# A two-layer hybrid decoder step: final states in other banks, the samples' end reordered, two transposes and one softmax shift moved

**Trace summary.** One profiled execution on the slowest core, in us unless ns is written; L12 is line 12 of the kernel. 1 busy time (PEld: TensorE's weight loads), 2 busy tenths in 40 slices (PEclk: granted clock), 3 DMA queues, 4 the chain that ended last, 5 costly groups with the idle time before them and its releaser, 6 DMA issues.

```text
span 1260.4 us, 33149 instructions
## 1 busy us (share of the span) xinstructions
PE 1213.2 (96%) x12636; PEld 1013.9 (80%) x12636; DVE 626.9 (50%) x1835; ACT 448.5 (36%) x1425; POOL 240.9 (19%) x442
## 2 busy tenths in 40 slices
PE   6999999998999999999999999999999999999896
PEld 5887777777979898877888867777788898989685
DVE  2263015445677777762122611255456677777512
ACT  1232124225455555550013211242444555555200
POOL 1110033000033333301111100411002333332010
PEclk9999899999999999998999998999998999999899
DMA  6674343335555556223457643325255555553242
GB/s 215 192 217 156 119 132 117 83 97 168 186 186 186 186 186 203 102 103 97 144 200 202 211 150 135 108 70 152 59 164 177 184 186 187 189 183 128 80 138 85
DMA packets 93828, 191.03 MB, mean 152 GB/s; under 512 B 17067, under 2 KB 52948, under 8 KB 89702
## 3 DMA queue, kind: packets, MB, share of 16 engines
q1 hardware_dynamic: 63430, 108.67, 26.5%
q0 software_dynamic: 25632, 71.85, 18.1%
q10 hardware_dynamic: 4608, 8.39, 1.8%
HBM read 174.93 MB, written 13.93 MB: 150 GB/s over the span
## 4 chain that ended last, share of the span: by engine, by line
PE 59%; issue 18%; POOLq 8%; DMA 3%; DVE 3%; POOL 3%; SPq 3%; ACT 2%; DVEq 0%; ACTq 0%; PEldq 0%
PE ps L613 23%; PE ps L1087 10%; POOLq L554 6%; PE ps L720 5%; PE ps L820 2%; PE ps L828 2%; PE ps L648 2%; DMA ring<-in_weights 1%; POOL kr L559 1%; PE ps L866 1%; POOLq L575 1%; SPq L351 1%; PE ps L640 1%; SPq L344 1%; POOL states L549 1%
## 5 line engine op out<-in xcount | busy, mean ns | idle before, releaser
L720 PE MATMUL ps<-scr,ring 32*128 32x256 f32 (+1 forms) x4096 | 462.7, 381 | 7.5 <-ACT QR L1153 5.0
L720 PE MATMUL ps<-wk,ring 32*128 32x260 f32 (+1 forms) x2048 | 458.6, 380 | 0.0
L720 PE MATMUL ps<-xc,ring 32*128 32x260 f32 (+1 forms) x2048 | 457.5, 381 | 0.0
L720 PEld LDWEIGHTS ps<-scr,ring 32*128 32x128 f32 x4096 | 407.1, 186 | 24.2 <-ACT QR L1153 6.1
L720 PEld LDWEIGHTS ps<-wk,ring 32*128 32x128 f32 x2048 | 375.1, 187 | 14.0 <-issue 10.3
L720 PEld LDWEIGHTS ps<-xc,ring 32*128 32x128 f32 x2048 | 374.4, 186 | 4.0
L613 PE MATMUL ps<-uT,ring 128*128 128x264 f32 (+1 forms) x1344 | 312.5, 394 | 6.5 <-ACT pt L1237 3.6
L613 PEld LDWEIGHTS ps<-uT,ring 128*128 128x128 f32 (+1 forms) x1344 | 247.2, 191 | 59.8 <-issue 15.2
L511 POOL DMA_DIRECT2D ring<-in_weights x122 | 65.3, 536 | 549.8 <-PE ps L613 325.7
L559 POOL DMA_DIRECT2D kr<-in_krope x256 | 135.0, 529 | 87.5 <-issue 74.6
L1087 PE MATMUL ps<-pt,ring 128*128 128x264 f32 x512 | 120.1, 399 | 3.6 <-DVEq L1947 3.6
(11 more groups left out here) (342 smaller groups left out, 1329.7 us busy)
## 6 DMA issues: line engine op xcount, KB each, us to landing
ring<-in_weights POOLq DMA_DIRECT2D x120, 512.0 KB, 4.2
lat<-in_lat SPq DMA_DIRECT2D x192, 128.0 KB, 3.7
rows<-rowscr SPq DMA_DIRECT2D x16, 1024.0 KB, 5.8
lat<-in_weights SPq DMA_DIRECT2D x8, 1024.0 KB, 5.0
kr<-in_krope POOLq DMA_DIRECT2D x256, 32.0 KB, 2.2
uT<-in_memk SPq DMA_DIRECT2D x16, 512.0 KB, 5.7
uT<-in_memv SPq DMA_DIRECT2D x16, 512.0 KB, 4.4
pt<-in_lat SPq DMA_DIRECT2D x64, 128.0 KB, 4.0
```

Of the source, the lines that this page charges most:

```text
L720: last = mm(ps[:, key_bank(b, n % TILES), 0:width], latT[p][rows_, w].rearrange("p g b -> p (g b)"), wkw[w][rows_, first:first + width], s ...
```

**Timings so far.**

| what | value |
|---|---|
| median of three runs | 1257.01 us |
| the profiled execution | 1262.08 us, span 1260.4 us |
| TensorE matmul busy | 1213.2 us (96%) |
| VectorE, ScalarE, GpSimd busy | 626.9, 448.5, 240.9 us |
| granted TensorE clock, mean | 0.977 |
| 276 to 292 us, last steps of layer 1's recurrence | TensorE busy 13.86 of 16.00 us |
| 297 to 304 us, start of its samples | TensorE busy 5.76 of 7.00 us |
| 335 to 366 us, sample 1 | TensorE busy 28.66 of 31.00 us |
| 552 to 570 us, end of its samples | TensorE busy 13.41 of 18.00 us, granted clock 0.86 |
| 570 to 632 us, its output tiles | TensorE busy 61.77 of 62.00 us, granted clock 0.96 |

**Task.**

```python
def mixer_layer(lp, x, ...):
    proj = rms_norm(x, lp['norm_g']) @ lp['w_in']
    ...
    ya, ssm_h = ssd_scan(xa, dt, a, ba, ca, h0)                    # A: state space, final state is an output
    ya = rms_norm((ya + d_skip * xa) * silu(z_a), lp['ssd_norm_g'])
    hb, ml_c, ml_n, ml_m = mlstm_scan(q_m, k_m, v_m, log_i, log_f, ...)   # B: C and n are outputs
    yb = rms_norm(sigmoid(o_raw) * hb, lp['ml_norm_g']) * silu(z_b)
    ...
    k_nope = rms_norm(einsum('bkr,rhd->bkhd', all_lat, lp['w_uk']), lp['kn_nope_g'])
    s = (einsum(q_nope, k_nope) + einsum(q_rope, all_kr)) * scale          # C: latent attention
    yc = einsum(einsum(softmax(s), all_lat), w_uv) * silu(z_c)
    ...
    yd = einsum(softmax(einsum(xq, mem_k) * X_HEAD_DIM ** -0.5), mem_v) * silu(z_d)   # D: memory
    return x + concatenate([ya, yb, yc, yd], axis=-1) @ lp['w_out'], new_state
```

**Change tried.** It moves the final states to banks 1, 6 and 5, each with its own signal and copy, the copies ahead of a table load of ScalarE. Steps 7 and 8 take the two transposes. One more cross-partition maximum, whose result nothing reads, is put ahead of the samples on GpSimd. In sample 1 the shift follows pair 6, the exponentials start at tile 16, the sum follows pair 11 and the context is at step 57. The roots of group B come in two parts, its product with the gate moves into sample 7, and the last denominators' sums go behind the last context and a quarter of output tile 0. The first halves of output tiles 0 and 1 are done ahead of the context's last product.

```diff
-TURN_AHEAD = {9: 0, 10: 1}
+TURN_AHEAD = {7: 0, 8: 1}
+SHIFT_AT, EXPS_AT, SUM_AT = (4, 6), (14, 16), (10, 11)      # index 1 is sample 1
+ZERO_AT, CONTEXT_AT, FIRST_CONTEXT_AT = 30, 54, 57
+MIX_ML_AT = (7, 3)
...
@@ GpSimd, ahead of the samples
+                nc.gpsimd.partition_all_reduce(sm[:, 0, 32:40], ones[:, 0:8], P, bass.bass_isa.ReduceOp.max)
                 decay(0)
@@ TensorE, keys
+                    if w == 0 and n in (1, 5):
+                        pe.wait_ge(*fin_out(l, 1 if n == 1 else 3))
@@ TensorE, final states (before: banks 0, 1, 2 and one signal)
                 pe.wait_ge(*weighted(l, 1))
+                ... vw x ktok into ps[:, 1]; last.then_inc(fin_mm.sem, 1)
+                pe.wait_ge(*st_out(l, 6))
+                ... xw x btok into ps[:, 6]; last.then_inc(fin_mm.sem, 1)
                 pe.wait_ge(*ry_out(l, 8))
+                ... cols x ktok into ps[0:1, 5]; last.then_inc(fin_mm.sem, 1)
...
-                pe.wait_ge(*fin_out(l, 1))
                 samples(l)
                 context(l, NB - 2, 0)
                 sums(l, 8, 0, ...)
-                pe.wait_ge(*k_sq(l, TILES * NB))
-                sums(l, 9, 2, [[(P, nsq_last[1][:, h, :])] for h in range(4)])
                 pe.wait_ge(*mx_in(l, NB))
...
                 mm(ps[0:8, 6, P:2 * P], sm[:, 1, 0:8], ident, start=True, stop=True).then_inc(mx_t.sem, 1)
+                ml_sums(0)      # two of the four sums of group B's norm
                 pe.wait_ge(*mx_d(l, 1))
                 mm(ps[:, 6, 256:264], ones[0:8, :], sm[0:8, 0, 48:56], start=True, stop=True).then_inc(mx_b.sem, 1)
+                ml_sums(2)
                 context(l, NB - 1, 1, final=True)
-                pe.wait_ge(*p_sum(l, 1))
-                mm(ps[:, 6, 64:128], ones, psums...).then_inc(den_mm.sem, 1)
+                pe.wait_ge(*n_out(l, 9))
+                out_tile(0, 0, 0, 4)
+                pe.wait_ge(*p_sum(l, 1))
+                mm(ps[:, 6, 64:128], ones, psums...).then_inc(den_mm.sem, 1)
                 by_feature(l)
                 pe.wait_ge(*mixed(l, 1))
-                out_tile(0, 0, 0, MIX_EARLY)
+                out_tile(0, 0, 4, MIX_EARLY)
+                out_tile(1, 1, 0, MIX_EARLY)
                 pe.wait_ge(*cr_out(l, 1))
...
                 out_tile(0, 0, MIX_EARLY)
-                for m in range(1, OUT_TILES):
+                out_tile(1, 1, MIX_EARLY)
+                for m in range(2, OUT_TILES):
@@ ScalarE, before the samples
+                three copies ps[:, 1], ps[:, 6], ps[0:1, 5] -> A1[:, 1024:2560], each behind its fin_mm
                 nc.scalar.preload_act_table_set(LN_EXP)
-                act.wait_ge(*fin_mm(l, 1))
-                fn(A1[:, 0:1024], ps[:, 0:2, :], ACT.Copy)
-                fn(A1[0:1, 1024:1536], ps[0:1, 2, :], ACT.Copy).then_inc(fin_out.sem, 1)
@@ ScalarE, end of the samples
                 root(nrs[:, 0:2, :], ps[:, 0:2, 0:T]).then_inc(n_rs.sem, 1)
+                act.wait_ge(*ml_ss(l, 1))
+                root(nrs_ml[:, 0:2], ps[:, 2:4, 0:T]).then_inc(ml_rs.sem, 1)
                 exps(l, NB - 1, 1, 0)
+                act.wait_ge(*ml_ss(l, 2))
+                root(nrs_ml[:, 2:4], ps[:, 4:6, 0:T]).then_inc(ml_rs.sem, 1)
                 save_states(l, NB - 1, 1)
-                act.wait_ge(*n_ss(l, 10))
-                root(nrs_ml, ps[:, 2:6, 0:T]).then_inc(n_rs.sem, 1)
@@ VectorE, sample 7
+                tt(pt[:, Z + 4:Z + 8, 0:SEQ], pt[:, Z + 4:Z + 8, 0:SEQ], xc[:, 8:12, 0:SEQ], ALU.mult)   # pair 3
@@ VectorE, end of the samples (mix_ml(first): pt[Z+4+c] *= col * nrs_ml for two c)
                 softmax_shift(l, NB - 1, 1)
-                softmax_sum(l, NB - 1).then_inc(p_sum.sem, 1)
                 ... four products with nrs, then n_out
+                mix_ml(0)
+                softmax_sum(l, NB - 1).then_inc(p_sum.sem, 1)
+                mix_ml(2).then_inc(mixed.sem, 1)
                 dve.wait_ge(*cx_mm(l, NB))
                 copy(ctxr, ps[:, 7, 128:512]).then_inc(cx_out.sem, 1)
-                dve.wait_ge(*n_rs(l, 10))
-                for c in range(4):
-                    stt(xc[:, 8 + c, :], xc[:, 8 + c, :], col(C_ML + c), nrs_ml[:, c, :], ALU.mult, ALU.mult)
-                dve.drain()
-                tt(pt[:, Z + 4:Z + 8, :], pt[:, Z + 4:Z + 8, :], xc[:, 8:12, :], ALU.mult)
-                dve.drain().then_inc(mixed.sem, 1)
```

More of the change, by code:

```diff
@@ L116 @@
 ENTRIES = TILES + 2
-ZERO_AT, CONTEXT_AT = 30, 54
+ZERO_AT, CONTEXT_AT, FIRST_CONTEXT_AT = 30, 54, 57
+SHIFT_AT, EXPS_AT, SUM_AT = (4, 6), (14, 16), (10, 11)
 WIDE = 520
-TURN_AHEAD = {9: 0, 10: 1}
+TURN_AHEAD = {7: 0, 8: 1}
 TURN_START = {1: (0, 2), 3: (0, 3), 9: (1, 0), 12: (1, 1), 15: (1, 2)}
@@ L286, in build @@
         n_in = sig("norm_in", 5)
-        n_sq, n_ss, n_rs, n_out = (sig(f"norm_{x}", NORMS) for x in ("squares", "sums", "rstd", "out"))
+        n_sq, n_out = (sig(f"norm_{x}", NORMS) for x in ("squares", "out"))
+        n_ss, n_rs = (sig(f"norm_{x}", NORMS - 1) for x in ("sums", "rstd"))
+        ml_ss, ml_rs = sig("ml_norm_sums", 2), sig("ml_norm_rstd", 2)
         mv_out, lv_mm, lv_out = sig("memv_out"), sig("latv_mm"), sig("latv_out")
@@ L298, in build @@
         ry_out, em_out = sig("rec_out", 8), sig("rec_emm", 4)
-        fin_mm, fin_out, fin_saved = sig("fin_mm"), sig("fin_out"), sig("fin_saved", 48)
+        fin_mm, fin_out, fin_saved = sig("fin_mm", 3), sig("fin_out", 3), sig("fin_saved", 48)
         rows_saved = sig("rows_saved", 64)
@@ L474, in _ @@
                 load_rows(l, 0)
[L475 to L478, removed]
+                sp.wait_ge(*fin_out(l, 3))
+                sp.dma_start(one("o_ssm", l), A1[:, 1536:2048]).then_inc(fin_saved.sem, 16)
+                sp.dma_start(one("o_C", l), A1[:, 1024:1536]).then_inc(fin_saved.sem, 16)
+                sp.dma_start(one("o_n", l), A1[0:1, 2048:2560]).then_inc(fin_saved.sem, 16)
                 sp.wait_ge(*fin_saved(l, 48))
@@ L776, in samples @@
                         no_context(l)
-                    if at == CONTEXT_AT and 0 < b < NB - 1:
+                    if 0 < b < NB - 1 and at == (FIRST_CONTEXT_AT if b == 1 else CONTEXT_AT):
                         context(l, b - 1, 1 - u)
@@ L1034, in _ @@
                 pe.wait_ge(*weighted(l, 1))
+                for h in range(HEADS):
+                    for m in range(2):
+                        last = mm(ps[:, 1, h * P:(h + 1) * P], vw[:, m, h * P:(h + 1) * P], ktok[:, m, h * P:(h + 1) * P],
+                                  start=m == 0, stop=m == 1)
+                last.then_inc(fin_mm.sem, 1)
+                pe.wait_ge(*st_out(l, 6))
                 for q in range(4):
                     for m in range(2):
[L1037 to L1042, removed]
+                        last = mm(ps[:, 6, q * P:(q + 1) * P], xw[:, m, q * P:(q + 1) * P], btok[:, m, (q // 2) * P:(q // 2 + 1) * P],
+                                  start=m == 0, stop=m == 1)
+                last.then_inc(fin_mm.sem, 1)
                 pe.wait_ge(*ry_out(l, 8))
@@ L1045, in _ @@
                     for m in range(2):
-                        last = mm(ps[0:1, 2, h * P:(h + 1) * P], cols[:, m, 28 + h:29 + h], ktok[:, m, h * P:(h + 1) * P],
+                        last = mm(ps[0:1, 5, h * P:(h + 1) * P], cols[:, m, 28 + h:29 + h], ktok[:, m, h * P:(h + 1) * P],
                                   start=m == 0, stop=m == 1)
@@ L1057, in _, with ml_sums @@
                 sums(l, 8, 0, [[(P, nsq_last[0][:, 2 * i + j, :]) for j in range(2)] for i in range(2)])
+                def ml_sums(first):
+                    pe.wait_ge(*n_sq(l, 10))
+                    pe.wait_ge(*k_sq(l, TILES * NB))
+                    for h in range(first, first + 2):
+                        last = mm(ps[:, 2 + h, 0:T], ones, nsq_last[1][:, h, :], start=True, stop=True)
+                    last.then_inc(ml_ss.sem, 1)
+                pe.wait_ge(*mx_in(l, NB))
                 pe.wait_ge(*k_sq(l, TILES * NB))
-                sums(l, 9, 2, [[(P, nsq_last[1][:, h, :])] for h in range(4)])
-                pe.wait_ge(*mx_in(l, NB))
                 for i in range(4):
@@ L1065, in _ @@
                 mm(ps[0:8, 6, P:2 * P], sm[:, 1, 0:8], ident, start=True, stop=True).then_inc(mx_t.sem, 1)
+                ml_sums(0)
                 pe.wait_ge(*mx_d(l, 1))
                 mm(ps[:, 6, 256:264], ones[0:8, :], sm[0:8, 0, 48:56], start=True, stop=True).then_inc(mx_b.sem, 1)
+                ml_sums(2)
                 context(l, NB - 1, 1, final=True)
-                pe.wait_ge(*p_sum(l, 1))
-                mm(ps[:, 6, 64:128], ones, psums.rearrange("p b k -> p (b k)"), start=True, stop=True).then_inc(den_mm.sem, 1)
                 def out_tile(m, c, first=0, end=MIX_TILES):
@@ L1091, in out_tile @@
                         last.then_inc(o_mm.sem, 1)
+                pe.wait_ge(*n_out(l, 9))
+                out_tile(0, 0, 0, 4)
+                pe.wait_ge(*p_sum(l, 1))
```

(35 more changed lines are left out.)

**Forecast.** TensorE, busy 96% of the span, was taken as the bound, leaving only holes around a layer's samples: about 9 us from states, transposes and shift plus 12 from the samples' end, 1257 - 21 = 1236 us, range 1227 to 1247.

**Effect.** Run time went down by 1.4%.

The changed kernel takes 1240.82 us (median of four runs, 1239.79 to 1243.83) against 1258.07 us for the kernel before in the same comparison: ratio 0.9858, 95% interval [0.9836, 0.9881], so 17 us or 1.4% faster. The profiled executions differ by more than the medians: that of before took 1262.08 us, above its median, and that of after 1239.79 us, the lowest of its four.

What follows compares the result with a forecast made beforehand.

Steps and rivals of the forecast that it cites:

- the new end of the samples: Samples' end, both layers: earlier last context, mixing off the path, second half tile; 4 us a layer certain, 9 with clock, 6 taken.
- the later shift of sample 1: Sample 1's shift at pair 6, early GpSimd maximum: ScalarE squares keys instead of waiting; 4 us back of a 5.0 us stall.
- the second half output tile: Samples' end: a second half tile laid over the wait for the context, part of the 6 us a layer taken there.
- VectorE's mixing of group B: Samples' end: 3.5 us of VectorE's mLSTM mixing taken off the path in each layer.
- the early cross-partition maximum: A first maximum run early on GpSimd, with sample 1's shift at pair 6; together 4 us back.
- The smaller terms: Before the samples: final states in other banks (2.5 us wait) and transposes at steps 7 and 8 (3 us back expected).
- The wait of the first keys for the final states: Final states in other banks: first key matmuls no longer wait for ScalarE's copy, 2.5 us in all.
- the transposes at steps 7 and 8: Two block transposes leave the recurrence's last steps, where weights wait 4.3 us for VectorE; 3 us back expected.

**Why the forecast was right.**

The forecast was 1236 us with a range of 1227 to 1247; 1240.82 us was measured. The direction and the main cause were forecast rightly. That the total came out as well was in part luck: one term had the wrong sign, and others that were larger than forecast made it good. Three kernels timed beside the kernel before (1260.46 us) show the terms, each on top of the one before it:

| what is added | forecast, us | measured, us |
|---|---|---|
| the new end of the samples | -12 | -14.7 (to 1245.75) |
| final states, transposes, early maximum, ScalarE's order | -5.5 | -13.2 (to 1232.53) |
| the later shift of sample 1 | -4 | +8.5 (to 1241.01) |
| in all | -21 (9.5 taken as 9) | -19.4 |

The last kernel lacks the second half output tile, which is worth nothing (below); the change itself, timed apart, took 17.2 us off.

**The main cause is the samples' end, and it was forecast in kind and a little small.** Put alone into the old kernel, the new end takes it from 1260.46 to 1245.75 us, 14.7 us. The step of the forecast was: 4 us a layer certain, 9 if TensorE kept its clock, 6 taken; 14.7/2 = 7.4 came. In the traces the stretch from the next-to-last context to the last output tile fell by 8.85 us in layer 1 and 7.31 in layer 2. The clock was kept: the granted clock of these stretches was 0.64 to 0.84 where it fell before, and is 1.00 after. What the clock cost before can be read from equal work at both speeds: the last context took 3.52 and 2.51 us against 1.86 for the context before it, the first half output tile 6.84 and 6.01 us against 16 x 0.223 = 3.57 us. In these two pieces that is 4.9 and 3.1 us, 8.0 of the 16.2; the other 8.2 us are holes closed, with what the clock cost the small pieces between them. The Trainium skill, "TensorE: Matmul & The Clock Gate", section "Part 1: The HAM clock gate", says that the array runs at 1.2 GHz unless it has been busy and at 2.4 GHz when it has. The trace agrees, with 0.57 granted after a stretch in which TensorE was busy 1.85 of 4 us, and 1.00 where it was busy without a hole.

**What closes the holes.** With the four sums of group B's norm put back ahead of the last maximum, so that TensorE again has nothing to do while VectorE works out that maximum, a layer's end takes 3.0 us longer: the last context starts 1.3 us later and runs at half clock (3.56 us instead of 1.94). So about 3 of the 8 us a layer in the traces (2 by the medians, 1245.33 against 1241.01 us for both layers) come from a piece of work of 2 us that was moved into a wait. The rest, about 5 us, is put down to what was done to VectorE's mixing of group B and to the roots: before, its four products and the multiplication with the gate (1.70 and 1.26 us, where the forecast had 3.5 in all) stood between the last context and the first output product, and TensorE waited 2.1 us for them, with half an output tile at 0.50 of the clock behind that wait. This share is argued from the trace: these pieces were not separated from one another by runs.

**The second half tile did nothing.** The forecast laid a second half output tile over the wait for the context's product. With tile 1 put back behind tile 0 the kernel took 1241.01 us, the same. VectorE had the context ready at 564.12 + 0.27 = 564.4 us, and TensorE, with half of tile 0 alone (8 of the 24 products from 563.29 us on), would not have asked before about 565: there was no wait left to cover.

**The step that failed is sample 1's shift.** The forecast gave it 4 us back; it costs about 8.5 us. With the shift back at pair 4 and all else as changed, the kernel takes 1232.53 us against 1241.01 for one with the later shift, timed beside it. Two things were wrong with the step.

- It took the early cross-partition maximum for a cure of the late first one. The first maximum that matters came 12.29 us after the copy of its input (12.43 us in the kernel before), while later ones come after some 7.5 us. The Trainium skill, "GPSIMD Engine Reference", section "2.1 Instruction dispatch", says that the first call of a newly loaded piece of code on this engine pays a load of about 6 us that no instruction of the profile shows. The excess here, 12.29 - 7.34 = 4.95 us, is of that size, but the early call of the change, which ran 67 us ahead, did not take it away; why, no run here shows.
- It looked at sample 1 alone. The shift moved from pair 4 to pair 6 lets TensorE go on in sample 1 (136 instructions in the worst 8 us instead of 80), but GpSimd's next maximum follows the first only after 34.06 us (35.27 in layer 2), and an undisturbed sample of keys takes some 31 us. VectorE waits 3.0 us for the maximum in sample 1 and 7.5 in sample 2, against 6.5 and 3.9 with the shift at pair 4: the same 10.4 us in all, moved (in layer 2 it grew, from 9.7 to 12.6). So the lateness turns up in sample 2: TensorE issues 66 instructions in 8 us where 156 are the rule, the granted clock falls to 0.81 and 0.76, and the next 8 us hold only 120. Why GpSimd takes longer between the first two maxima in this order (32.89 and 30.24 us with the shift at pair 4) stays open; the added time lies behind its DMA issues.

**The smaller terms held, and were larger than forecast.** The wait of the first keys for the final states went from 2.5 us to none, and the stretch from the first of the state products to the first key shrank from 7.15 to 5.85 us in layer 1. The recurrence up to its last product takes 2.25 us a layer less, 4.5 in both, with the transposes at steps 7 and 8 and its 4.3 us of waits gone, where 3 were forecast; behind it the states give 2.6 in both, where 2.5 were forecast. A swap that the forecast did not read at all, one copy of ScalarE ahead of the exponentials of a later head, goes with a wait that fell from 3.6 to 1.9 us. None of these parts was run alone. By the traces they account for some 9 of the 13.2 us that the parts besides the end and the shift are worth. The other 4 us or so are not explained: the traces put them into the samples, which took 513.9 us in both layers with the new end alone and 507.7 with the shift at pair 4 and the rest of the change, and such a difference is within what single traces vary.

**What to carry to other kernels.**

A wait of TensorE is to be priced with the clock that it takes from the work behind it: here, at the samples' end, holes and half clock cost about the same. The price is not fixed: in sample 1 one hole of 1.9 us went with a clock of 0.79 and one of 3.0 us with 1.00. Put small pieces of work that are due anyway into the waits of the last serial chain (2 us of sums were worth 2 to 3 us a layer). Before a stall is moved out of the way, look at the period of the engine behind it: if that engine needs longer for a round than the others give it, the stall only moves to the next round.

**What was not expected of the hardware.**

- GpSimd's cross-partition maximum shows as 0.39 us, but it comes 7.2 to 8.3 us after the copy in front of it, and 12.3 to 13.7 us the first time in each layer, with an early call or without.
- The clock came back at once behind a busy context: 0.57 during the last context, 1.00 in the output products that followed without a hole. Before, a further wait of 2.1 us followed in layer 1 and the clock fell a second time, to 0.50 for some 7 us.
